# Order of three loads, a set of hidden differences and two hidden-form transfers around the turn from the up to the down projection

**Profile.** The page is one execution under the profiler, slowest core; times in us unless marked ns, Lnnn a source line. Parts: engine busy times, 40 slices in busy tenths (PEclk is TensorE's granted clock), DMA queues, the critical chain, the costliest instruction groups (busy, mean ns, idle before and its releaser), DMA issues.

```text
span 2419.7 us, 48723 instructions
## 1 busy us (share of the span) xinstructions
PE 2392.3 (99%) x18890; PEld 2361.9 (98%) x18890; DVE 1801.7 (74%) x2697; ACT 1091.7 (45%) x1715; POOL 181.8 (8%) x280
## 2 busy tenths in 40 slices
PE   8999999999999999999999999999899999999999
PEld 8999999999999999999999999999899999999999
DVE  7466565665647664498888888888987888887887
ACT  5345353453535443364444444444544444444443
POOL 0000000000000100130000000000011110111110
PEclk9999999999999999999999999999999999999999
DMA  5323323333332523424443344444755555665554
GB/s 182 117 86 112 105 84 101 95 99 90 103 107 85 167 86 124 137 91 157 150 137 138 140 152 152 152 150 146 272 164 160 161 165 174 180 180 172 164 161 132
DMA packets 116111, 334.72 MB, mean 138 GB/s; under 512 B 13048, under 2 KB 20856, under 8 KB 116000
## 3 DMA queue, kind: packets, MB, share of 16 engines
q1 hardware_dynamic: 88352, 222.14, 28.1%
q0 software_dynamic: 26208, 106.60, 15.1%
q10 hardware_dynamic: 1440, 4.47, 0.5%
HBM read 274.07 MB, written 59.09 MB: 138 GB/s over the span
## 4 chain that ended last, share of the span: by engine, by line
PE 87%; DVE 7%; DMA 4%; issue 2%; ACT 0%; SPq 0%; DVEq 0%; ACTq 0%
PE psum L872 45%; PE psum L635 35%; DMA wa<-in_wpairs 3%; DVE wp_lo L1774 3%; DVE forms_lo L1786 1%; PE psum L791 1%; PE psum L660 1%; PE psum L717 1%; DVE ws L1806 1%; PE psum L731 1%; PE psum L760 1%; PE psum L675 0%; PE psum L693 0%; PE psum L691 0%; PE psum L709 0%
## 5 line engine op out<-in xcount | busy, mean ns | idle before, releaser
L635 PE MATMUL psum<-act_tiles,w_hi 128*128 128x272 f32 x4544 | 758.6, 289 | 0.0
L872 PE MATMUL psum<-forms_hi,wp_hi 128*128 128x272 f32 x3528 | 740.0, 288 | 15.9 <-DVE wp_lo L1774 15.1
L872 PE MATMUL psum<-forms_hi,wp_lo 128*128 128x272 f32 x3528 | 739.9, 289 | 0.0
L872 PE MATMUL psum<-forms_lo,wp_hi 128*128 128x272 f32 x3528 | 738.3, 288 | 0.0
L635 PEld LDWEIGHTS psum<-act_tiles,w_hi 128*128 128x128 f32 x4544 | 642.7, 188 | 7.0 <-issue 4.0
L872 PEld LDWEIGHTS psum<-forms_hi,wp_hi 128*128 128x128 f32 x3528 | 557.3, 188 | 21.1 <-DVE wp_lo L1774 12.0
L872 PEld LDWEIGHTS psum<-forms_lo,wp_hi 128*128 128x128 f32 x3528 | 561.5, 189 | 0.0
L872 PEld LDWEIGHTS psum<-forms_hi,wp_lo 128*128 128x128 f32 x3528 | 555.3, 188 | 0.0
L1218 ACT ACTIVATE wp_hi<-ws 128x1024 fp32r<-128x1024 f32 x252 | 267.6, 1062 | 470.8 <-PE psum L872 241.6
L635 PE MATMUL psum<-act_tiles,w_lo 128*128 128x272 f32 x2272 | 468.8, 288 | 0.0
L1409 DVE TENSOR_TENSOR w_lo<-w_raw,w_hi 128x512 fp32r<-128x512 f32 x288 | 200.3, 705 | 217.7 <-ACT w_hi L958 216.7
(11 more groups left out here) (320 smaller groups left out, 1948.5 us busy)
## 6 DMA issues: line engine op xcount, KB each, us to landing
wa<-in_wpairs SPq DMA_DIRECT2D x248, 512.0 KB, 5.1
w_raw<-in_wstream SPq DMA_DIRECT2D x291, 256.0 KB, 2.7
hidden_forms<-hid POOLq DMA_DIRECT2D x32, 952.0 KB, 4.7
hid<-hidden_forms POOLq DMA_DIRECT2D x31, 952.0 KB, 7.8
out_yT<-cbuf POOLq DMA_DIRECT2D x62, 272.0 KB, 4.5
form_raw<-hidden_forms SPq DMA_DIRECT2D x7, 1088.0 KB, 10.7
res<-in_xT POOLq DMA_DIRECT2D x16, 272.0 KB, 4.2
kc_sb<-in_kcT POOLq DMA_DIRECT2D x8, 512.0 KB, 4.5
```

The source lines that it names most:

```text
L635: last = nc.tensor.matmul(out[0:m, half, :], w[:, w_slot, col:col + m], x[:, half * HB:(half + 1) * HB], start=start and n_ == 0, stop=sto ...
L872: return nc.tensor.matmul(BANKS[i], weights[:, w, s], form[:, k, :], start=STARTS[i] and k == 0 and n_ == 0, stop=k == HALF - 1 and n_ == ...
```

**Starting point.**

- time, median of 3 runs: 2419.2 us (2418.68 to 2420.42)
- profiled execution, its own time: 2421.32 us
- its span in the trace: 2419.7 us
- PE busy: 2392.3 us (99%)
- VectorE (DVE) busy: 1801.7 us (74%)
- ScalarE (ACT) busy: 1091.7 us (45%)
- DMA moved: 334.72 MB, mean 138 GB/s
- granted TensorE clock, mean: 0.999

**Computes.**

```python
hn = rms_norm(x, p['norm2_w'])
x = x + jnp.square(jax.nn.relu(hn @ p['w_up'])) @ p['w_down']
```

**Modification.** Three edits. (1) SyncE loads A21 ahead of A22 for every step but the turn's own; at the turn (step 33) A21 goes between forms 5 and 6 rather than behind both. A21 waits for S3 of the step before, A22 for the `wp_lo` of A22 of the step before, which VectorE makes after S3. (2) The last up pair's `hidden_terms` run in the first down step behind `refill(t, 0)` and not at that step's start. (3) GpSimd issues the load of hidden tile 0 before the store of pair 31's forms; the load of tile 1 stays behind that store.

```diff
--- before.py
+++ after.py
@@ -409,9 +409,11 @@
                     sp.wait_ge(wp_lo_ready, (p * 7 + (PLACE[5] - 9)).v)
                     load(p, A22)
 
-                def load_a21_a11(p):
+                def load_a21(p):
                     sp.wait_ge(s3_ready, (p + (-1)).v)
                     load(p, A21)
+
+                def load_a11(p):
                     load(p, A11)
 
                 def load_a12(p):
@@ -419,8 +421,9 @@
                     load(p, A12)
 
                 def load_pair(p):
+                    load_a21(p)
                     load_a22(p)
-                    load_a21_a11(p)
+                    load_a11(p)
                     load_a12(p)
 
                 def load_form(i):
@@ -431,14 +434,15 @@
                     sp.dma_start(form_lo_raw(i), hid_dram[0:HALF, :, i, :].rearrange("k p t -> p k t")
                                  ).then_inc(form_loaded[i % 4], 16)
 
+                load_a21(Step(2))
                 load_a22(Step(2))
-                sp.wait_ge(wp_lo_ready, len(PLAIN_W) + PLACE[0] + 1)
-                load_a21_a11(Step(2))
+                load_a11(Step(2))
                 load_a12(Step(2))
                 with sp.Fori(0, PAIRS - 3) as i:
                     load_pair(Step(3, 1, i))
+                load_a21(Step(PAIRS))
                 load_a22(Step(PAIRS))
-                load_a21_a11(Step(PAIRS))
+                load_a11(Step(PAIRS))
                 for par in range(2):
                     sp.wait_ge(hid_stored[par], 16 * (HALF // 2))
                 load_form(0)
@@ -447,8 +451,9 @@
                     load_form(i)
                 load_a22(Step(PAIRS + 1))
                 load_form(5)
+                load_a21(Step(PAIRS + 1))
                 load_form(6)
-                load_a21_a11(Step(PAIRS + 1))
+                load_a11(Step(PAIRS + 1))
                 load_a12(Step(PAIRS + 1))
                 with sp.Fori(0, PAIRS - 2) as i:
                     load_pair(Step(PAIRS + 2, 1, i))
@@ -571,7 +576,11 @@
                                    ).then_inc(hid_stored[b], 16)
 
                 hidden_forms(Step(0))
-                up_pairs(pool, hidden_forms)
+                hidden_forms(Step(1))
+                with pool.Fori(0, PAIRS // 2 - 2) as i:
+                    hidden_forms(Step(2, 2, i))
+                    hidden_forms(Step(3, 2, i))
+                hidden_forms(Step(PAIRS - 2))
 
                 def load_hidden(t, first=False):
                     b = t.mod(2)
@@ -582,6 +591,8 @@
                     pool.dma_start(hid[:, b, 0:7, :], src).then_inc(hid_loaded[b], 16)
 
                 for b in range(2):
+                    if b == 1:
+                        hidden_forms(Step(PAIRS - 1))
                     pool.wait_ge(hid_stored[b], 16 * (PAIRS // 2))
                     load_hidden(Step(b), True)
 
@@ -2011,8 +2022,6 @@
                     if end:
                         last_down()
                         return
-                    if first:
-                        hidden_terms(Step(PAIRS - 1))
                     wp_lo_part(p, 3)
                     if first:
                         form_lo_part(4, FORMS_UP + 4)
@@ -2032,6 +2041,8 @@
                         dve.wait_ge(top_added, (t * 16).v)
                     c22(p)
                     refill(t, 0)
+                    if first:
+                        hidden_terms(Step(PAIRS - 1))
                     sum_2(p + 1)
                     if not first:
                         dve.wait_ge(low_added, (t * 16).v)
```

**Estimate beforehand.** PE was taken to bound the MLP, waiting 9.5 us at the turn and 2.5 us in the down steps. The terms -2.8 + 0.9 + 1.3 = -0.6 us gave 2418.6 us, no change, range 2415.5 to 2422.5 us.

**After the run.** Change in run time: -0.18%.

| | before | after |
|---|---|---|
| time, median of 22 runs each | 2418.34 us | 2413.95 us |
| lowest and highest | 2415.23 to 2421.48 | 2412.78 to 2416.16 |
| ratio, 95% interval | | 0.9982 [0.9976, 0.9989] |
| profiled execution, its own time | 2421.32 us | 2415.70 us |
| its span in the trace | 2419.7 us | 2414.1 us |

The kernel is 4.4 us (0.18%) faster, and its times scatter over 3.4 us where those of before scatter over 6.3 us.

The account below looks back on a forecast made before the run.

Parts of the forecast that it names:

- the sum's first term: Down steps: A21 leaving about 2.6 us earlier removes nearly all 2.5 us of PE's waits and a little more: -2.8 us.
- the early load of tile 0: At the turn: GpSimd's load, leaving about 1718 us among form loads ScalarE already waits for, delays the chain: +1.3 us.
- The up steps: Steps before the turn: they show no wait, so the new load order is worth nothing there.
- The moved differences: At the turn: 1.53 us of VectorE work only moved inside its gapless stretch; VectorE then idles for `wp_hi`: +0.9 us.
- Form 6 and tile 1: At the turn: form 6 leaves some 3.5 us later behind A21, tile 1 arrives later; both should just fit.

**Why the prediction was wrong.**

**Main cause of the outcome.** The gain comes from the load of weight block A21, which in every down step now leaves 2.8 us ahead of A22 and 3.5 us earlier in the step than before (the prediction had reckoned with 2.6 us). VectorE's sum S1 = A21 + A22 needs both blocks, and TensorE (PE) stops when S1 comes too late. With the new load order alone the kernel took 2413.22 us beside 2416.98 us before; with A21 still first but held back in the down steps until A22 could leave, it took 2416.67 us. So the head start in the down steps is worth 3.45 us, and the order as such nothing that shows (2416.67 beside 2416.98 us, ratio 0.9997 [0.9988, 1.0006]). The landings show why. Before, A21 was the second of three loads issued together, took 9.1 us in the median and up to 11.2 us to land, and each of S1's waits, 12.4 us in all, ended with its landing. Now it lands in 3.6 us, and A22, which S1 needs last, lands at most 3.4 us behind VectorE's write of `x_first` in the step, where the later block had landed up to 6.1 us behind it; undisturbed, S1 starts 3.95 us behind it. That this is the path shows step by step: in the eight traces 28 down steps are longer than 21.00 us, eleven of them before; in each of them the later block landed 4.96 us or more behind `x_first`, and in every other step 4.84 us or less. All 30 down steps behind the turn then took 21.00 us, where those eleven had been longer by 7.3 us in all.

**The forecast was no change, and the kernel is 4.4 us faster.** The prediction took 2418.6 us, with a range from 2415.5 us; the kernel took 2413.95 us beside 2418.34 us before. The failing step is the sum's first term, what the load order gives. It was put at -2.8 us; alone the load order gave -3.8 us beside before on one chip and -4.0 us on another. The mechanism was right, S1's waits for weights in the down steps, and the size was not:

- The term was read from PE's waits in the down steps, 2.5 us for `wp_lo` and a little more. The whole view had 3.3 us, and the same trace has 7.3 us over 21.00 us a step there. A wait of PE is counted from the modelled end of the last matmul, 0.29 us behind its start while matmuls start every 0.125 us, and the first matmuls behind it are slower: 0.45 us were lost where the row said 0.19 us. The step lengths had this number, and the prediction didn't take it.
- One trace is one draw. The down steps were stretched by 7.3 us before, by 2.4 and 4.8 us in two other traces with the old order, and by 1.6 us with A21 first but held back, which was the fastest of its 11 executions. The times put the median at about 3.4 us. That the predicted 2.8 us came so near is luck: a view that showed too little was read from an execution that had lost more than most.
- The load order helped the turn too, which the sum left out. With it ScalarE got form 1, one of the seven transfers of hidden forms that it splits at the turn, 10.9 us behind the turn's start and not 12.3 us, and the turn was 1.1 us shorter in both traces of that kernel. The times don't show this gain apart from the 3.45 us: both together would be more than the 3.8 to 4.0 us measured, within their intervals.

Two smaller things went the same way, and one did nothing. The cost of the early load of tile 0 was put at +1.3 us and came out near +0.3 us, by a difference of medians, and the sum started from 2419.2 us, the median of three runs, where that of 22 is 2418.34 us. The up steps, said to show no wait, have 3.1 us of waits of PE both before and after, so that no gain from them was right all the same.

**The moved differences: right, by the traces.** The prediction said that moving the last pair's four differences and sums inside VectorE's gapless stretch gains nothing, that VectorE would then idle 0.9 us for ScalarE's `wp_hi`, and that this is the price. VectorE idled 0.83 us there. Where form 1 came only 0.2 us late the turn's first step was 0.6 us shorter and its second 1.5 us longer: +0.9 us, of which form 1 may account for 0.2 us. No run moved them alone.

**The early load of tile 0: right in mechanism, too large in size.** GpSimd's earlier load of hidden tile 0 was to delay form 1 by some 1.3 us. In one trace of the whole change form 1 came 2.7 us later than with the load order alone, in the other 0.2 us later. By the times both edits together cost 1.2 us (2414.59 to 2413.37 us on one chip), which leaves about 0.3 us for this one on the median; with that load alone moved, and the rest as before, the kernel took 2417.24 us beside 2416.98 us (0.9998 [0.9989, 1.0007]), and in its trace form 1 came 0.84 us later and the turn was 0.82 us longer. The delay fits the Trainium skill, "DMA: Bandwidth & Descriptors", section "Issuing engines are not separate DMA queues", by which transfers issued by different engines run on the same 16 DMA engines and interleave; the trace with the long wait agrees (6.15 us for form 1, with the tile load issued 7 us before it came), the other shows only 3.16 us, no more than the 3.4 us without the early load.

**Form 6 and tile 1: they just fit, as forecast.** Form 6 leaves behind A21 now, and ScalarE waited 1.05 us for it. It waited as long (1.08 us) with the load order alone, where the turn was the shorter one. Tile 1, the second hidden tile that GpSimd loads back, held nobody up: ScalarE has no wait for it.

**What the sum should have been.** Load order -3.8 to -4.0 us, the other two edits +1.2 us: -2.6 to -2.8 us, so 2415.5 to 2415.7 us from the 2418.34 us before, at the lower end of the range. Measured were -4.4 us in 22 runs each (0.9982 [0.9976, 0.9989]) and, between the medians, -2.8 us on another chip, where the interval doesn't exclude no change (0.9993 [0.9984, 1.0002]). The two intervals overlap; no experiment explains the 1.6 us between them, so their cause stays open.

**What to carry to other kernels.**

Measure what a recurring wait costs by the distance between two equal events in the repeated step, not by the idle time that the profile gives the matrix engine, which here was short by 4.0 us over 11 stops. A median over loads of different kinds says little; take the load that somebody waits for, and look when it lands. A load whose buffer is free earlier than its neighbour's should not queue behind the neighbour's wait: 2.8 us of head start in every step was enough to end all the stops of the down steps. Moving work inside a stretch in which an engine has no gap only moves it, and costs what the engine then has to wait in the old place.

**What the runs showed of the hardware.**

Of three 512 KB loads issued within 1.1 us of each other, the first landed in 7.2 to 7.6 us, the second in 8.9 to 9.1 us and the third in 9.6 to 9.7 us (medians of a trace, in four traces), whichever block came first or second. With the first of them 2.8 us ahead of the others it landed in 3.5 to 3.6 us, and the others took 8.0 to 8.2 us and 9.8 to 10.1 us (four traces). The same program had ScalarE wait 6.15 us for form 1 in one execution and 3.16 us in another; nothing in the runs shows what decides it. A stop of PE of 0.19 us by its row cost 0.45 us of the stream.
